# Pacing the last 43 weight loads, and splitting the last 17 chunks into single loads

**Profile.** How to read it: one execution, slowest core, us unless ns; L and a number is a source line. 1 busy time by engine, 2 the same in 40 slices (tenths; PEclk the granted TensorE clock), 3 DMA queues, 4 the chain that set the end, 5 groups by cost and what they waited for, 6 DMA issues and landing times.

```text
span 1056.8 us, 8829 instructions; the slowest of 8 cores (1040.0 to 1056.8 us)
## 1 busy us (share of the span) xinstructions
PE 830.2 (79%) x3759; PEld 337.8 (32%) x3759; DVE 140.4 (13%) x473; ACT 128.6 (12%) x262; POOL 7.4 (1%) x50
## 2 busy tenths in 40 slices
PE   6999999999999677877667767866676676766764
PEld 6867674222232222222223223222212222222221
DVE  3343210100111202012000003011111110200000
ACT  4532011200011101111100001010101011110000
POOL 0000000000000000000000000000000000000000
PEclk8888998888998988999998898899989989898997
DMA  9999998999999999999999999999999999999994
GB/s 261 329 345 342 329 343 285 286 336 344 348 333 344 338 348 340 347 340 342 345 350 342 344 340 346 345 345 339 344 345 344 348 343 342 342 342 343 344 338 175
DMA packets 33786, 351.97 MB, mean 333 GB/s; under 512 B 3816, under 2 KB 4209, under 8 KB 6097
## 3 DMA queue, kind: packets, MB, share of 16 engines
q1 hardware_dynamic: 33604, 351.15, 97.5%
q10 hardware_dynamic: 144, 0.26, 0.1%
HBM read 348.14 MB, written 3.31 MB: 333 GB/s over the span
## 4 chain that ended last, share of the span: by engine, by line
DMA 60%; PE 37%; DVE 1%; SPq 1%; ACT 0%; issue 0%; DVEq 0%
DMA ring<-in_pairs 52%; PE bank L463 24%; DMA ring<-in_singles 4%; PE bank L645 3%; DMA ring<-in_tails 3%; PE bank L667 2%; PE bank L727 2%; DMA ring<-in_mix 2%; PE bank L728 1%; PE bank L729 1%; PE bank L768 1%; PE bank L528 0%; SPq L376 0%; PE bank L586 0%; PE bank L871 0%
## 5 line engine op out<-in xcount | busy, mean ns | idle before, releaser
L463 PE MATMUL bank<-ring,uT 128*64 128x512 f32 (+1 forms) x1352 | 344.8, 653 | 93.4 <-DMA ring<-in_pairs 84.6
L463 PE MATMUL bank<-ring,hT 128*64 128x512 f32 x568 | 148.6, 669 | 68.9 <-DMA ring<-in_pairs 68.3
L463 PEld LDWEIGHTS bank<-ring,uT 128*64 128x64 f32 x1352 | 98.9, 148 | 313.5 <-issue 184.3
L463 PEld LDWEIGHTS bank<-ring,hT 128*64 128x64 f32 x568 | 49.0, 153 | 165.7 <-issue 165.0
L463 PE MATMUL bank<-late_slots,uT 128*64 128x512 f32 (+1 forms) x296 | 70.1, 611 | 23.5 <-DMA late_slots<-in_pairs 18.7
L1342 DVE COPY gate_ext<-par_b 128x8 f32<-128x8 f32 (+1 forms) x22 | 3.7, 170 | 385.6 <-PE bank L783 365.1
L1050 ACT ACTIVATE tapped<-gate_ext,par_b 128x66 f32<-128x66 f32 x86 | 31.0, 431 | 175.4 <-DVE gate_ext L1344 175.4
L463 PEld LDWEIGHTS bank<-late_slots,uT 128*64 128x64 f32 x296 | 20.3, 142 | 69.8 <-issue 39.8
L1349 DVE SCALAR_TENSOR_TENSOR tapped<-gate_ext,par_b,tapped 128x66 f32<-128x66 f32 x172 | 38.0, 283 | 33.3 <-ACT tapped L1050 32.6
L727 PE MATMUL bank<-u_high,w_high 128*128 128x282 f32 x128 | 40.9, 320 | 0.4 <-DVE w_low L1095 0.4
L728 PE MATMUL bank<-u_low,w_high 128*128 128x282 f32 x128 | 39.3, 307 | 0.0
(11 more groups left out here) (216 smaller groups left out, 426.7 us busy)
## 6 DMA issues: line engine op xcount, KB each, us to landing
ring<-in_pairs SPq DMA_DIRECT2D x89, 2048.0 KB, 32.6
ring<-in_mix SPq DMA_DIRECT2D x47, 1024.0 KB, 23.3
late_slots<-in_pairs SPq DMA_DIRECT2D x17, 2048.0 KB, 32.7
ring<-in_singles SPq DMA_DIRECT2D x20, 1024.0 KB, 26.9
ring<-in_tails SPq DMA_DIRECT2D x6, 1536.0 KB, 28.9
early_slots<-in_mix SPq DMA_DIRECT2D x7, 1024.0 KB, 15.8
late_slots<-in_singles SPq DMA_DIRECT2D x7, 1024.0 KB, 27.1
late_slots<-in_mix SPq DMA_DIRECT2D x6, 1024.0 KB, 15.7
```

Of the source, the lines that this page charges most:

```text
L463: m = pe.matmul(out[TW * j:TW * j + TW, 0:rhs[j].shape[-1]], lhs[j], rhs[j], start=first, stop=last)
```

**Old kernel.**

| what | before |
|---|---|
| time, median of 2 runs | 1059.4 us (1052.83 to 1065.97) |
| the profiled execution's own time | 1058.88 us |
| its span on the slowest core (core 2) | 1056.8 us |
| spans of cores 0 to 7 | 1047.9, 1046.5, 1056.8, 1055.3, 1046.3, 1040.0, 1048.8, 1042.2 us |
| PE busy on core 2 | 830.2 us (79%) |
| DMA on core 2 | 351.97 MB, mean 333 GB/s |
| chain that ended last, by engine | DMA 60%, PE 37% |

**Reference program.**

```python
def conv_ffn(u, buf, w_up, conv_w, conv_b, w_down):
    S = u.shape[1]
    g, a = jnp.split(u @ w_up, 2, axis=-1)
    ext = jnp.concatenate([buf.astype(g.dtype), g], axis=1)
    gc = conv_b + sum(conv_w[j] * ext[:, j:j + S] for j in range(CONV_WIDTH))
    h = jax.nn.silu(gc) * a
    return h @ w_down, ext[:, -CONV_PAD:]

for layer in range(DEPTH):
    u = rms_norm(x, norm_mix[layer])
    y = mlstm_mixer(u, ...) if layer % 2 == 0 else pool_mixer(u, ...)
    x = x + y
    u = rms_norm(x, norm_ffn[layer])
    y, cbuf = conv_ffn(u, st_conv[layer], w_up[layer], conv_w[layer], conv_b[layer], w_down[layer])
    x = x + y
out = rms_norm(x, norm_final)
```

**Modification.** One constant of the plan changes, and the loop that issues loads gets one more wait. From `IN_STEP` on (the first chunk of the last down-projection) SyncE waits, ahead of each load, until the load two places before it in the plan has landed. The waits for free slots stay. With `N_LAST = 17` the 43 chunks become 13 pairs and 17 singles, the very last one still in two halves; singles at the end may take any slot.

```diff
-N_LAST = 5
+N_LAST = 17
 N_SINGLE = FIRST_PAIR - FFN0 + 1 + N_LAST
+IN_STEP = FFN1 + N_FFN - FT
...
-            for (name, at, chunks, width), (slot, old, _) in zip(LOADS[1:], PLACE[1:]):
+            for n, ((name, at, chunks, width), (slot, old, _)) in enumerate(zip(LOADS[1:], PLACE[1:]), 1):
                 c = chunks[0]
...
+                if c >= IN_STEP:
+                    before_last, _, times = PLACE[n - 2]
+                    sp.wait_ge(landed[before_last], 16 * times)
                 if c == N_CHUNKS - 1:
```

**Effect.** The kernel now needs 0.83% more time.

The changed kernel took 1061.2 us (median of 11 runs), the kernel before 1054.5 us (10 runs). The ratio is 1.0083 with a 95% interval of 1.0061 to 1.0106: it is slower by 0.8%, some 9 us. That is more than the two medians differ by, as the ratio leaves out the executions of either kernel in which one die ran at a lower clock (in one of them 0.87 instead of 0.92) and took some per cent longer. The profiled execution took 1060.7 us. The one of before, at 1058.9 us, lay 4 us above the median of its kernel, so the two profiles differ by less than the runs do.

What follows compares the result with a forecast made beforehand. The prediction took the loads to bound the kernel, with DMA engines busy 0.99 of the time at 345 GB/s. Its terms summed to -7 + 3 = -4 us on the slowest core, about 1054 us, range 1039 to 1069 us.

Steps and rivals of the forecast that it cites:

- 3 us for the loads: Paced loads: lost unevenness between engines that a deep queue absorbs, allowed 0.1 us for each of 30 loads, +3 us.
- 7 us at the end: Behind the loads: engines stay together, so the 2 MB state store ends within some 2 us of y, about 1049, -7 us.
- one load in flight covers the start of the next: Paced loads: start estimated at 1.7 us; one pair covers 6.1 us, one single 3.0 us, so two in flight cost nothing.
- The loads bound this stretch: Where the change acts: DMA engines busy 0.99 of the time at 345 GB/s, TensorE working 21 of 30 us.
- no byte was saved: Paced loads: the change removes no byte, it cuts the queue from about five loads to two.
- the slowest engine kept setting when loads land: End of the loads: the lagging engine still sets when the last load lands; no size of its own.
- The strongest way to the other side: Paced loads: long starts or engines lagging by turns cost 30 loads 0.7 us each, 21 - 7 = 14 us slower, 1073 us.

**Why the prediction was wrong.**

The prediction added 3 us for the loads and took off 7 us at the end: some 4 us faster. The kernel became some 9 us slower. In the two profiles the loads account for 7.9 us of it and the end for 0.7. The time stayed within the predicted range and within 2%, but that owes something to luck: the predicted 1054 us (the sum itself gives 1055) started from a kernel before of 1059.4 us, the median of two runs, and over ten runs that was 1054.5. The change itself was missed by some 13 us.

**What the loads lost: the mis-sized term.** The prediction allowed 0.1 us for each of 30 paced loads, 3 us in all, for unevenness between DMA engines. Measured, the 13 paced pairs lost nothing between the two kernels (80.0 against 80.1 us for their 26 MB), and each of the 17 paced singles lost 0.46 us: their 17 MB took 58.4 us instead of 50.5. These 7.9 us are the main cause of the measured slowdown (ratio 1.0083, some 9 us). It takes both halves of the change: with the 17 singles but no pacing the time was that of before (ratio 0.9995, 50.8 us for the 17 MB), and when each load waited for the one three places ahead instead of two, the 17 MB took 51.3 us. With pacing but only five singles they took 53.7 us.

**Why a single is too short.** The prediction took it that one load in flight covers the start of the next, 3.0 us against 1.7. The start was right: with one load in flight, 1 MB took 4.9 us and 2 MB 8.0, which leaves 1.8 us independent of size. What it took too lightly is that the wait ends on the slowest of 16 engines. In the paced singles the engines report a load over 1.6 us from first to last, in the paced pairs over 2.3 us. An engine that is that much ahead needs 1.8 + 1.6 = 3.4 us of work while the next load starts, and a single gives it 3.0; a pair needs 1.8 + 2.3 = 4.1 and gives 6.1; two singles give 6.0 for 1.8 + 2.8 = 4.6, by the spread measured there. The sum is over only in the first case, and only there did the DMA share fall, to 0.91 from 0.99 and 1.00. The traces' DMA packets show the engines run dry: over the paced singles of the changed kernel 1.4 of the 16 engines had no packet to move, on the mean of time and cores, and 2.8 of them 1.8 us after an issue. Over its paced pairs it was 0.04 engines, and over the same 17 singles 0.05 without any pacing, 0.03 where only the pairs were paced. That the loss needs the short queue and the small load together was shown by the runs. The Trainium skill, "DMA: Bandwidth & Descriptors", section "Anatomy of one DMA — SWDGE (gpsimd) path", gives a DMA a fixed cost of about 2 us that does not grow with its bytes; the 1.8 us agree, here on a queue of SyncE. The Trainium skill, "DMA: Bandwidth & Descriptors", section "Bandwidth", advises batching DMAs to at least 1 MiB; here such loads moved at 340 GB/s in a deep queue and at 315 with two in flight, so the size alone did not decide.

**The gain at the end: the cause was mistaken.** The prediction took 7 us off because the 2 MB state store landed 9 us after y would have, which it put down to engines left behind by the loads. This step failed outright: what held the store was not the loads but a small store ahead of it. The pacing did bring the engines together, from a spread of about 9 us to 2, and SyncE was no longer held on its first store (0.52 us instead of 11.96). Yet SyncE's wait for that store at the end was the same. This is its row for the changed kernel's slowest core (engine and line, what it waited for: us in total, times, longest us); before, the row of the slowest core also read 10.7:

```profile
SPq L453 <- DMA out_c_sample<-c_state: 10.7, 1, 10.7
```

With the engines together at the last load, 15 of them finished the store within 8 us of it and one 12 to 15 us after it, on all 8 cores. That one engine had to write the whole of `out_pool_u` first, a small store issued ahead: 46 rows of 4 KB in two transfers, which the trace has as 46 packets on one engine, some 0.16 us each, over 7 us in all. The 128-row stores are shared out, 8 packets to an engine. So the 2 MB store ends on one engine alone. These are windows near the end, first of the kernel before (core 2), then of the changed kernel (core 0), with the DMA share and GB/s as the last two columns; 0.06 is one engine of 16:

```profile
1051.20:1055.70 4.50, 0.00 (x0) 0.00 (x0) 0.00 (x0) 0.00 (x0) 0.00 (x0) 0.50 0.06 24
...
1052.50:1057.20 4.70, 0.00 (x0) 0.00 (x0) 0.00 (x0) 0.00 (x0) 0.00 (x0) 0.50 0.06 24
```

Paced or not, the 2 MB store landed 6.5 to 7.3 us after the last of these 4 KB packets, on every core where that came after the last load, 63 of the 64 of all eight kernels. Leaving out another small store, a copy of 56 KB, changed nothing. When nothing paces the loads, this engine can be ahead of the others and begin its small stores sooner. These are the same waits in the kernel with 17 singles and no pacing, on core 0, where no 4 KB packet was left when the last load landed, and on core 5, where the last was done 8.1 us after it:

```profile
SPq L450 <- DMA out_c_sample<-c_state: 2.4, 1, 2.4
...
SPq L450 <- DMA out_c_sample<-c_state: 11.5, 1, 11.5
```

On the mean of the cores the 4 KB packets were done about 3 us after the last load in that kernel, and the 2 MB store landed 9.7 us after it. In the paced kernels it was 5.4 to 6.8 us, and 12.5 to 13.7 for the store. So pacing takes the lead away and tends to lose, by about 3 us, at the end, where the prediction hoped to gain. In the profile of the kernel before the packets were done 5.6 us after the last load and the store took 12.6 us; there only 0.7 us of this shows. Against the kernel with 17 singles and no pacing, loads and end of the changed kernel add up to 11.3 us, where the ratios give 9.2: single traces are good to some 2 us. No run shares the small store out among the engines, so what that would gain is open; y, which does not wait for it, landed 7.0 us after the last load in the changed kernel and the 2 MB store 13.3, so I estimate up to 6 us.

**What held.** The loads bound this stretch, no byte was saved, and the slowest engine kept setting when loads land: the paced pairs landed at the pace of the unpaced ones although the spread between engines fell to a quarter. The strongest way to the other side, 0.7 us lost by each of 30 loads through a start longer than a single or engines lagging by turns, came nearest to what happened (14 us slower, where some 9 were measured), but it spread the loss over pairs and singles alike, counted the gain at the end as well, and stood at 1073 us.

**What to carry to other kernels.**

How many loads must be in flight follows from the start of a load plus the spread between the DMA engines, not from the start alone; work the sum out for the smallest load in the stream, since here 1 MB behind 1 MB fell short where 2 MB behind 2 MB did not. Where a large store ends late on one engine, look at what that engine had to write ahead of it before counting on the loads to cure it; here it was a store of 23 rows, which ran on a single engine, and the row of the DMA share near the end (0.06) already showed it in the kernel before.

**What the runs showed of the hardware.**

- A load alone in flight, on all 8 cores at a time, took 4.9 us for 1 MB and 8.0 us for 2 MB from issue to landing: 1.8 us and 3.1 us for each MB.
- With a deep queue the 16 engines of a core drift apart and stay so: the 16 reports of one load came over 8 to 10 us on the mean in the two kernels without pacing, while the loads landed at an even 3.0 us for each MB.
- Two stores of 23 rows of 4 KB each, from SBUF to HBM, ran on one engine: 46 packets, one behind the other, some 0.16 us each. The 128-row stores behind them ran on all 16, and the 2 MB one among them landed 6.5 to 7.3 us after the last of the 46 packets, on 63 of 64 cores of eight kernels.
